# A decoder step on eight cores: another head and tail of the weight stream, and five loads ahead instead of nine from step 90 on

## The diff under test

The first load of the stream is SyncE's first instruction. `vec` and `rows_raw` are issued by ScalarE's queue, `con` behind the first load. `rows_raw` has 64 rows instead of 128, and `con` loses the permutation matrix and most of the hand-out columns: together 0.23 MB less. The order of the halo is made by three copies instead of the permutation.

In the second feed-forward block the conditioning step (8, 1, 0) stands before the third last "down" step. That "down" step is loaded whole and split in quarters, and all four of its quarters are split; the last hidden unit is turned and split one step earlier. The low part of the last conditioning unit is made between the two halves of the second last "down" step.

From step 90 on a load waits for the fifth step back.

```diff
             if j >= 2:
+                if f and j == FF_UNITS - 1:
+                    out.append(between[0])
                 out.append(("down", f, j - 2))
-        return out + between + [("down", f, FF_UNITS - 2), ("down", f, FF_UNITS - 1)]
+        return out + between[f:] + [("down", f, FF_UNITS - 2), ("down", f, FF_UNITS - 1)]
...
-QUARTERED = (("down", 1, FF_UNITS - 2), ("down", 1, FF_UNITS - 1))
+QUARTERED = tuple(("down", 1, FF_UNITS - n) for n in (3, 2, 1))
+LOADED_WHOLE = 1
...
 RAW_SLOTS = 9
+SHALLOW_FROM, SHALLOW = 90, 5
...
-            return n == 0 or c == 0
+            return n < len(QUARTERED) - 1 or c == 0
...
-            sync.dma_start(vec[:], vectors).then_inc(vec_in, 16)
-            sync.dma_start(rows_raw[:], row_vectors).then_inc(rows_in, 16)
-            sync.dma_start(con[:], consts).then_inc(con_in, 16)
             for i in range(N_STEPS):
+                if i == 1:
+                    sync.dma_start(con[:], consts).then_inc(con_in, 16)
...
                 if i >= RAW_SLOTS:
-                    sync.wait_ge(step_done, i - RAW_SLOTS + 1)
-                if STEPS[i] in QUARTERED:
+                    sync.wait_ge(step_done, i + 1 - (RAW_SLOTS if i < SHALLOW_FROM else SHALLOW))
+                if STEPS[i] in QUARTERED[LOADED_WHOLE:]:
...
+            act.dma_start(vec[:], vectors).then_inc(vec_in, 16)
+            act.dma_start(rows_raw[0:ROW_PARTS], row_vectors).then_inc(rows_in, 16)
...
-                if step in QUARTERED:
+                if step in (QUARTERED[0], QUARTERED[2]):
                     hi_quarters(QUARTERED.index(step))
-                    if step == QUARTERED[0]:
-                        copy_mod(N_MOD - 1, COLS - 1)
+                if step == QUARTERED[1]:
+                    hi_quarters(1, [0])
+                    hi_cond_rows(i - 1, N_MOD - 1, COLS - 1)
+                    hi_quarters(1, [1])
+                if step == QUARTERED[2]:
+                    copy_mod(N_MOD - 1, COLS - 1)
...
-                if step in QUARTERED:
+                if step in (QUARTERED[0], QUARTERED[2]):
                     lo_quarters(QUARTERED.index(step))
+                if step == QUARTERED[1]:
+                    lo_quarters(1, [0])
+                    lo_cond_rows(N_MOD - 1, COLS - 1)
+                    lo_quarters(1, [1])
```

More of the change, by code:

```diff
@@ L101 @@
 LAST_OF_FFN1, LAST_OF_MIXER = AT["down", 0, FF_UNITS - 1], AT["out", len(OUT_PAIRS) - 1]
-LAST_ADA = AT["ada", N_MOD - 1, COLS - 1, 1]
 LATE_UNITS = ((5, 0), (6, 0), (6, 1), (7, 0), (7, 1), (8, 0))
-HANDED_OUT = {i + (2 if step[1:3] in LATE_UNITS else i != LAST_ADA): step[1:3]
+HANDED_OUT = {i + (2 if step[1:3] in LATE_UNITS else 1): step[1:3]
               for i, step in enumerate(STEPS) if step[0] == "ada" and step[3] == 1}
 ROWS_LO_AT = {i + (step[1:3] == (6, 0)): step[1:3] for i, step in enumerate(STEPS) if step[0] == "ada" and step[3] == 1}
-TAKEN_UP = {i + is_split(i): unit for i, unit in HANDED_OUT.items() if i != LAST_ADA}
+TAKEN_UP = {i + is_split(i): unit for i, unit in HANDED_OUT.items() if unit != (N_MOD - 1, COLS - 1)}
 SPLIT_STEPS = [i for i in range(N_STEPS) if is_split(i)]
@@ L150 @@
 ROWS = ROWS_B + ROWS_G
-REST_ROW = 64
+REST_ROW = 32
+ROW_PARTS = 2 * REST_ROW
 V_WDW = 0
@@ L160 @@
 C_WINDOWS = C_ONEHOT + ROWS
-C_PERM = C_WINDOWS + GROUPS * KEPT
-C_IDENT = C_PERM + TOKENS
+C_IDENT = C_WINDOWS + GROUPS * KEPT
 C_HAND_OUT = C_IDENT + TOKENS
-C_REST = C_HAND_OUT + TOKENS
-C_ALL = C_REST + 1
+C_REST = C_HAND_OUT + 2
+C_HALO = C_REST + 1
+C_ALL = C_HALO + 1
+ROWS_PARTS_READY = 6
 COND_ROWS = 4
@@ L295, in quarter_split, with quarter_landed @@
         def quarter_split(n, c):
-            return n == 0 or c == 0
+            return n < len(QUARTERED) - 1 or c == 0
+        def quarter_landed(n, c, k):
+            if n < LOADED_WHOLE:
+                i = AT[QUARTERED[n]]
+                return raw_ready[i % RAW_SLOTS], 16 * (i // RAW_SLOTS + 1)
+            return quarter_ready[n][2 * c + k], 16
         def quarter(n, c, k):
@@ L328, in turn_released @@
         def turn_released(n):
-            special = {T_CONV: (ext_ready, 2), T_POOL: (pooled_ready, 1), T_POOL_MIX: (pool_mix_ready, GROUPS),
+            special = {T_CONV: (ext_ready, 3), T_POOL: (pooled_ready, 1), T_POOL_MIX: (pool_mix_ready, GROUPS),
                        T_MEAN: (centred, 1), T_VAR: (ln_std, 1)}
@@ L405, in row_everywhere @@
             def row_everywhere(out, row, stop):
-                return nc.tensor.matmul(out[0:TOKENS], onehot[:, row:row + 1].broadcast_to([P, TOKENS]),
-                                        rows_split[:], start=True, stop=stop)
+                return nc.tensor.matmul(out[0:TOKENS], onehot[0:ROW_PARTS, row:row + 1].broadcast_to([ROW_PARTS, TOKENS]),
+                                        rows_split[0:ROW_PARTS], start=True, stop=stop)
             def gain_row(n, c):
@@ L433, in hand_out_mod @@
                 if u == 0:
-                    pe.wait_ge(rows_ready, 4)
+                    pe.wait_ge(rows_ready, ROWS_PARTS_READY)
                     pe.wait_ge(con_in, 16)
@@ L481, in down_in_quarters @@
                         else:
-                            pe.wait_ge(quarter_ready[n][2 * c + k], 16)
+                            pe.wait_ge(*quarter_landed(n, c, k))
                             pe.wait_ge(hid_whole_ready, 1)
@@ L525, in turn_hidden, with turn_tokens @@
                 ins.then_inc(turn_done, 1)
-            def turn_in_order(use, tokens_in):
+            def turn_tokens(use, tokens_in):
                 free_turn(use)
@@ L531, in turn_in_order @@
                 for c in range(CHUNKS):
-                    ins = nc.tensor.matmul(out[:, c], tokens_in[0:TOKENS, c * P:(c + 1) * P],
-                                           con[0:TOKENS, C_PERM:C_PERM + TOKENS], start=True, stop=True)
+                    ins = nc.tensor.transpose(out[:, c], tokens_in[0:TOKENS, c * P:(c + 1) * P],
+                                              con[0:TOKENS, C_IDENT:C_IDENT + TOKENS])
                 ins.then_inc(turn_done, 1)
@@ L573, in _ @@
                     turn_norm(TURN_NORM_AT[i])
-                if step in (("ada", 3, 0, 1), ("down", 1, FF_UNITS - 3)):
-                    turn_hidden(0 if kind == "ada" else 1, FF_UNITS - 1)
+                if step in (("ada", 3, 0, 1), ("ada", 8, 1, 0)):
+                    turn_hidden(int(step[1] == 8), FF_UNITS - 1)
                 if i == CONV_T_AT:
                     pe.wait_ge(u_ready, 1)
-                    turn_in_order(T_CONV, u_tok)
+                    turn_tokens(T_CONV, u_tok)
                 if i == POOL_T_AT:
@@ L607, in split_hi, with hi_quarters @@
                 nc.scalar.activation(w_hi[:, n % HI_SLOTS], w_raw[:, i % RAW_SLOTS], ACT.Copy).then_inc(w_hi_ready, 1)
-            def hi_quarters(n):
+            def hi_quarters(n, halves=range(COLS)):
                 act.wait_ge(step_done, SPLIT_STEPS[len(SPLIT_STEPS) + n - HI_SLOTS] + 1)
-                for c in range(COLS):
+                for c in halves:
                     for k in range(2):
                         if quarter_split(n, c):
-                            act.wait_ge(quarter_ready[n][2 * c + k], 16)
+                            act.wait_ge(*quarter_landed(n, c, k))
                             nc.scalar.activation(quarter_of_hi(n, c, k), quarter(n, c, k)[0],
@@ L688, in hi_cond_rows @@
                 act.wait_ge(step_done, i + 1)
-                act.wait_ge(*((cond_rows_lo, u) if u else (rows_ready, 4)))
+                act.wait_ge(*((cond_rows_lo, u) if u else (rows_ready, ROWS_PARTS_READY)))
                 nc.scalar.activation(cond_hi[:], tile_of(STEPS[i]), ACT.Copy).then_inc(cond_rows_hi, 1)
@@ L718, in _ @@
                         root(0)
-                    if h == 1:
+                    if h == 1 and (s, c) != (N_MOD - 1, COLS - 1):
                         hi_cond_rows(i, s, c)
@@ L734, in _ @@
                         hi_hidden(step[1], step[2] - 1)
-                if step in (("ada", 3, 0, 1), ("down", 1, FF_UNITS - 3)):
-                    hi_hidden(0 if kind == "ada" else 1, FF_UNITS - 1)
-                if step in QUARTERED:
+                if step in (("ada", 3, 0, 1), ("ada", 8, 1, 0)):
+                    hi_hidden(int(step[1] == 8), FF_UNITS - 1)
+                if step in (QUARTERED[0], QUARTERED[2]):
                     hi_quarters(QUARTERED.index(step))
-                    if step == QUARTERED[0]:
-                        copy_mod(N_MOD - 1, COLS - 1)
+                if step == QUARTERED[1]:
[4 more added lines that the diff above has]
+                    copy_mod(N_MOD - 1, COLS - 1)
                 if step == ("down", 0, FF_UNITS - 1):
@@ L750, in _ @@
                     t = turned(T_CONV, CHUNKS, TOKENS)
-                    nc.scalar.activation(conv_ext[:, :, 0:CONV_P], t[:, :, 0:CONV_P], ACT.Copy).then_inc(ext_ready, 1)
-                    nc.scalar.activation(conv_ext[:, :, CONV_P + HALO:], t[:, :, CONV_P:],
```

(45 more changed lines are left out.)

## What the kernel has to compute

```python
mod = (silu(c) @ w_ada + b_ada).reshape(bsz, 9, 1, 1024)        # shift, scale, gate x 3
x = x + 0.5 * gt1 * swiglu(rmsnorm(x, g_ffn1) * (1 + sc1) + sh1, w_ffn1_up, w_ffn1_down)
proj = (rmsnorm(x, g_mix) * (1 + scm) + shm) @ w_in              # 1024 -> 512 a, 512 g, 512 pool
v = silu(layernorm(causal_depthwise_conv(a * sigmoid(g), w_dw, b_dw)))   # width 31
p = einsum(trailing means over 2/4/8/16 minus the token, w_pool) * pool_scale
x = x + gtm * (concat([v, p]) @ w_out)
x = x + 0.5 * gt2 * swiglu(rmsnorm(x, g_ffn2) * (1 + sc2) + sh2, w_ffn2_up, w_ffn2_down)
y = rmsnorm(x, g_final)        # swiglu: 1024 -> 2 x 2816 -> 1024
```

## Baseline

| What | Value |
|---|---|
| median of 3 runs | 376.08 us (375.01 to 379.48) |
| the profiled execution: its time, span of its slowest core | 375.51 us, 373.7 us |
| busy PE, DVE, ACT | 306.9, 248.2, 207.7 us |
| read from HBM | 118.97 MB |
| transfers: all, and mean rate | 119.67 MB, 320 GB/s |
| a 1 MB load of the stream, median from issue to landing | 22.9 us |
| one matmul of 512 columns in the last products | 0.23 us |

### Its profile

One profiled execution on the slowest core, in us unless ns is written; L12 is line 12 of the kernel. 1 busy time (PEld: TensorE's weight loads), 2 busy tenths in 40 slices (PEclk: granted clock), 3 DMA queues, 4 the chain that ended last, 5 costly groups with the idle time before them and its releaser, 6 DMA issues.

```text
span 373.7 us, 3692 instructions; the slowest of 8 cores (369.1 to 373.7 us)
## 1 busy us (share of the span) xinstructions
PE 306.9 (82%) x1378; PEld 167.2 (45%) x1378; DVE 248.2 (66%) x214; ACT 207.7 (56%) x230; POOL 2.1 (1%) x8
## 2 busy tenths in 40 slices
PE   0466559999999999745989976599999999989983
PEld 0011227665665666211546631354555555555541
DVE  2002527886877787311857898878988787768764
ACT  1063146775666666122477434495867777666653
POOL 0000000000000000000000000000000000000000
PEclk9998869999999999995899998999999999999998
DMA  7999999999999999999999999999999999999921
GB/s 183 332 333 329 338 345 338 353 339 340 345 306 338 347 340 340 344 345 349 340 330 333 349 337 331 331 350 331 348 340 335 345 346 339 326 351 336 292 101 32
DMA packets 18167, 119.67 MB, mean 320 GB/s; under 512 B 2199, under 2 KB 2327, under 8 KB 4070
## 3 DMA queue, kind: packets, MB, share of 16 engines
q1 hardware_dynamic: 17954, 119.07, 94.5%
q0 software_dynamic: 112, 0.22, 0.2%
q10 hardware_dynamic: 84, 0.15, 0.1%
HBM read 118.97 MB, written 0.52 MB: 320 GB/s over the span
## 4 chain that ended last, share of the span: by engine, by line
DMA 62%; PE 21%; DVE 8%; ACT 6%; issue 1%; SPq 1%; ACTq 0%
DMA w_raw<-stream 62%; DVE w_lo L813 6%; PE main L394 5%; ACT w_hi L607 5%; PE main L386 3%; PE main L389 3%; PE acc L394 2%; PE acc L386 2%; PE acc L389 2%; PE main L426 1%; SPq L366 1%; DVE taps L919 1%; DVE scaled L905 1%; PE acc L484 0%; PE acc L479 0%
## 5 line engine op out<-in xcount | busy, mean ns | idle before, releaser
L813 DVE TENSOR_TENSOR w_lo<-w_raw,w_hi 128x2048 fp32r<-128x2048 f32 x74 | 169.2, 2291 | 56.8 <-ACT w_hi L607 56.4
L607 ACT ACTIVATE w_hi<-w_raw 128x2048 fp32r<-128x2048 f32 x74 | 141.3, 1914 | 62.5 <-DMA w_raw<-stream 62.3
L386 PE MATMUL main<-w_hi,hm_hi 128*102 128x512 f32 (+1 forms) x200 | 80.1, 401 | 5.5 <-ACT w_hi L607 5.3
L389 PE MATMUL main<-w_hi,hm_lo 128*102 128x512 f32 (+1 forms) x200 | 79.3, 397 | 0.0
L426 PE MATMUL main<-w_raw,cond 128*32 128x512 f32 x288 | 45.6, 729 | 33.5 <-DMA w_raw<-stream 33.5
L394 PE MATMUL main<-w_lo,hm_hi 128*102 128x512 f32 (+1 forms) x200 | 56.9, 406 | 3.7 <-DVE w_lo L813 3.1
L386 PEld LDWEIGHTS main<-w_hi,hm_hi 128*102 128x102 f32 (+1 forms) x200 | 31.5, 157 | 25.5 <-issue 10.9
L394 PEld LDWEIGHTS main<-w_lo,hm_hi 128*102 128x102 f32 (+1 forms) x200 | 28.1, 155 | 29.8 <-DVE w_lo L813 20.5
L830 DVE SCALAR_TENSOR_TENSOR cond_rows<-main,con,cond_hi 128x512 fp32r<-128x512 f32 x18 | 13.5, 748 | 39.0 <-ACT cond_hi L690 39.0
L389 PEld LDWEIGHTS main<-w_hi,hm_lo 128*102 128x102 f32 (+1 forms) x200 | 31.6, 158 | 13.9
L690 ACT ACTIVATE cond_hi<-main 128x512 fp32r<-128x512 f32 x18 | 10.6, 590 | 37.7 <-PE main L426 37.7
(11 more groups left out here) (97 smaller groups left out, 217.1 us busy)
## 6 DMA issues: line engine op xcount, KB each, us to landing
w_raw<-stream SPq DMA_DIRECT2D x110, 1024.0 KB, 22.9
w_raw<-stream SPq DMA_DIRECT2D x8, 256.0 KB, 18.7
x<-x_in SPq DMA_DIRECT2D x1, 448.0 KB, 13.1
con<-consts SPq DMA_DIRECT2D x1, 310.5 KB, 5.6
rows_raw<-row_vectors SPq DMA_DIRECT2D x1, 256.0 KB, 4.0
wp<-w_pool SPq DMA_DIRECT2D x1, 256.0 KB, 29.1
y_out<-hm SPq DMA_DIRECT2D x1, 144.0 KB
y_out<-hm ACTq DMA_DIRECT2D x1, 144.0 KB
```

The lines of the kernel that those rows point to most:

```text
L386: nc.tensor.matmul(out[c], x_hi[kk], hi[:, kk, cols], start=start and kk == 0, stop=False)
L389: nc.tensor.matmul(out[c], x_lo[kk], hi[:, kk, cols], start=False, stop=False)
L607: nc.scalar.activation(w_hi[:, n % HI_SLOTS], w_raw[:, i % RAW_SLOTS], ACT.Copy).then_inc(w_hi_ready, 1)
L813: nc.vector.tensor_tensor(w_lo[:, i % RAW_SLOTS], w_raw[:, i % RAW_SLOTS], w_hi[:, n % HI_SLOTS].bitcast(F32), ALU.subtract).then_inc(w_lo ...
```

## On the chip

The kernel now needs 0.69% more time.

The changed kernel takes 379.73 us, the median of 16 runs, beside 377.26 us for the kernel before in as many runs: a ratio of 1.0069, 95% interval 1.0052 to 1.0086. The forecast was 369.8 us. The profiled execution took 380.01 us and its slowest core 378.2 us, beside 375.51 and 373.7 before. Busy times: PE 327.7, DVE 248.4, ACT 207.7 us. VectorE and ScalarE do what they did; TensorE is busy for 20.8 us more, though it issues 1374 matrix products instead of 1378.

What follows compares the result with a forecast made beforehand. The prediction took the weight stream through one queue as the bound, TensorE almost level. From 376.1 us it took 2.0 for the head and 4.3 for the tail, depth nothing: 369.8 us, 8 times in 10 between 365.5 and 374.5.

Steps and rivals of the forecast that it cites:

- the smaller constants: At the kernel's start: 0.23 MB fewer constants to load were to take off another 0.7 us.
- the 4.3 us of the tail: Last load's landing to first residual: quartering a product and moving the hand-out bring 15.6 us near TensorE's 11.3, saving 4.3.
- almost level: From 315 to 325 us TensorE is busy 9.85 of 10 us, nearly matching the weight stream, whose DMA share is 1.01.
- The head: Start of the stream: issuing its first load first saves up to 1.4 us, fewer constants 0.7; taken as 2.0 us.
- The depth: Five slots leave 9.9 us from issue to landing, enough by bandwidth; counted as nothing, possibly 1 or 2 us gained.
- The way to a slower kernel: With five slots, loads still land after 12.5 us; steps cost 3.6 instead of 3.1 us, 22 steps add 11: 380.8 us.

## Review

### Why the prediction was wrong

The forecast was 369.8 us, 1.7% faster; the kernel became 0.69% slower (interval 0.52 to 0.86%). Two terms of the sum failed: the smaller constants, taken as a gain, cost about 3 us, and the 4.3 us of the tail were not there to be had.

**The main cause is that the row vectors were cut from 128 to 64 rows.** With them padded to 128 rows again, and all else of the change left in, the kernel takes 0.9979 of the time before (0.9949 to 1.0009) instead of 1.0069: 0.0090 of 377.26 us, or 3.4 us, more than the whole loss. In two kernels run beside each other, both with loads waiting for the ninth step back again (nine back, below), the same edit is worth 2.9 us (376.77 us with 64 rows, 373.88 with 128). It is this one:

```diff
-REST_ROW = 64
+REST_ROW = 32
+ROW_PARTS = 2 * REST_ROW
...
-                return nc.tensor.matmul(out[0:TOKENS], onehot[:, row:row + 1].broadcast_to([P, TOKENS]),
-                                        rows_split[:], start=True, stop=stop)
+                return nc.tensor.matmul(out[0:TOKENS], onehot[0:ROW_PARTS, row:row + 1].broadcast_to([ROW_PARTS, TOKENS]),
+                                        rows_split[0:ROW_PARTS], start=True, stop=stop)
```

The prediction took this edit as 0.13 MB less to load, as part of "0.23 MB fewer constants another 0.7 us". It did not ask who reads the rows. TensorE does, in one-hot products. Some spread one row to all tokens; the others have a result that nobody reads and only keep the engine busy. Two things are seen in them:

- Those that only keep TensorE busy are there to hold its full clock through the norms. With 64 rows they take as long (2.09 us for eight, 2.10 before) and no longer do it: from 256 to 272 us the granted clock is 0.89 on all eight cores, where it was 1.00 on all. There, ahead of the second block, it fell on 20 of the 24 cores of the three profiled kernels whose products of this kind have 64 rows, and on none of the 40 of the five with 128. With these products alone back at 128 rows the kernel is at 1.0039 (1.0015 to 1.0063, which overlaps with the changed kernel's interval). The page "TensorE: Matmul & The Clock Gate" of the Trainium skill says, under "What's actually happening", that the clock is set by how busy TensorE has been recently. Here the busy time of these products was the same and the clock was not, so the time alone does not tell the two cases apart.
- A product of 64 rows between products of 128 stands further from its neighbours: 0.73 us from the start of the first to the start of the third instead of 0.47. With those that spread a row alone back at 128, the kernel is at 1.0024 (0.9999 to 1.0049). The page "TensorEngine Tiling (Array Packing)" of the Trainium skill says under "Key Properties" that switching the tiling mode drains TensorE. The spacing is in line with that, 0.41 us from start to start where it is 0.24 without a change of rows; that a product of 64 rows is another mode is not shown by the trace.

In the mixer, ahead of the second block, the clock is lower too: the mean granted clock of the eight cores from 155 to 245 us is 0.80, where it was 0.88; with both kinds back at 128 rows it is 0.85 (0.87 with nine back too), with the busy-keeping products alone back 0.82, and with the spreading ones alone 0.84. So the spreading products may cost time by the clock as well as by the spacing, and how much each of the two costs stays open.

**The stream was not what bounded the second half.** The prediction wrote that TensorE was "almost level" with the stream and then counted by the stream. TensorE was busy for 9.85 of 10 us there, and has hardly any slack to make up what it loses ahead of the second block. It ends the first "up" product of that block 4.0 us late on the mean of the cores (268.57 us instead of 264.56) and the last one 3.6 us late.

**The tail: 4.3 us forecast, nothing found.** The step that failed is the comparison of the 15.6 us from the landing of the last load on the chain to the first residual with 11.3 us of TensorE's work: the difference was taken as time that another order could win. Most of it is not. The chain of waits told of one load; TensorE was still at the step ahead of it for about 2 us, and in those 15.6 us it was busy for 13.9. In windows of the kernel before, on the core that the prediction read, TensorE had little idle time to give:

```profile
350.00:355.00 5.00, 5.00 (x24) 2.94 (x23) 3.63 (x2) 2.65 (x4) 0.00 (x0) 1.00 0.96 292
...
360.00:365.00 5.00, 4.36 (x19) 2.73 (x20) 4.21 (x7) 4.89 (x9) 0.00 (x0) 1.00 0.03 10
365.00:370.00 5.00, 2.26 (x7) 0.64 (x5) 4.03 (x7) 2.03 (x6) 0.00 (x0) 1.00 0.00 0
```

Each line has us and the busy time of TensorE first. With 3.96 us busy from 355 to 360, the idle time from 350 to TensorE's end at 367.3 is 1.04 + 0.64 + 0.04 = 1.7 us. By these windows no order of the same products could give 4.3, and none of the 1.7 was won either. From the last "up" product to the last low product (high data by the low part of the weights) it took 11.52 us before, 12.27 in the changed kernel, and 11.66 with 128 rows and loads waiting for the ninth step back again.

**The head: 2.0 us forecast, part of it there.** With the first load ahead of the small ones TensorE starts 1.35 us earlier, as the 1.4 us of the forecast had it; the other 0.7, for the smaller constants, is the term that turned into the loss. By the third last "down" of the first block 0.5 us are left in the changed kernel's profile, and 1.3 to 2.0 in the five other profiles with this head; the kernel before and the same kernel with loads waiting for the fifth step back from step 90 on (depth five) differ by 0.7 there, so no sharper figure can be had from single executions. Head and tail together, with 128 rows and the ninth step back, are worth 0.25% (0.9975, interval 0.9948 to 1.0001).

**The depth: counted as nothing, and it is nothing while TensorE keeps up.** Depth five, put alone into the kernel before, measures 1.0000 (0.9973 to 1.0026); with 128 rows it is 0.9979 beside 0.9975 at nine back. With 64 rows it may cost 0.23%, about 0.9 us (1.0069 beside 1.0046, intervals overlapping). The reason given was not quite right: the prediction took 5.5 us from landing to release, which holds only while TensorE keeps up. In the changed kernel, 4 us behind, a load waited 13.6 us on core 3 ahead of the switch, so that at 3.1 us a load some four slots held landed loads (an estimate), and of five slots that leaves about one outstanding: the DMA share fell to 0.34 in ten us. TensorE lived on the landed loads and was busy for 9.96 of those ten us. But behind the hole the wait from landing to release is down to 6.0 us, and the second block takes 86.93 us on the mean of the cores, 1.1 more than with nine back. The way to a slower kernel that the prediction named, five slots too few for the stream in every step, is thus not what made the loss; once TensorE was late, the switch seems to have added up to 1 us to it.

**Open.** With 128 rows the stretch through the mixer took 94.9 and 94.8 us, and 93.9 before, but 94.6 in the kernel before with depth five, whose mixer is unchanged. So no loss is shown there. The other way of turning the convolution's input, with three copies instead of two, lies in this stretch; it was not tried alone.

### What to carry to other kernels

Before a constant is made smaller, look at which engine reads it: the operand that got shorter here also took rows from TensorE's products, in the very places that were there to hold its clock. When two engines are level, count the forecast by both; idle time of TensorE, from the windows, bounds what a new order of its products can bring, whatever the chain of waits says. A hole in the load queue is a loss only if the reader runs dry: compare its busy time in the same window, and then how long landed loads wait for it behind the hole, since a lead that is used up there is missing later.

### What the hardware showed that was not expected

- Products of 64 rows that take the same time as those of 128 (eight in 2.09 and 2.10 us) did not hold the granted clock (0.89 from 256 to 272 us on all cores, against 1.00). With loads waiting for the ninth step back and 64 rows, seven of eight cores fell; with the products that spread a row at 128 rows and those that only keep TensorE busy at 64, five fell and three did not.
- Going from 128 rows to 64 and back cost 0.26 us around a one-hot product and the product behind it, at the full clock (0.73 instead of 0.47 us from the first start to the third).
- With five loads ahead instead of nine from one step on, no load was issued for 14.6 us on every core. How deep the hole in the stream became differed: from 284 to 298 us the DMA share was 0.54 on the mean of the cores in the kernel whose TensorE was furthest behind, and 0.87 in the kernel before with this edit alone.
